# A hybrid decoder layer on eight cores: the mixer's chunks in another order, its input weights loaded at another pace

## What was changed

The order of chunks in the lists FIRST, MIXED and MAIN is another. The two column blocks of the chunk ("a", 2) are projected around the sum of squares, VectorE takes two gates and then two products, and of the six weight loads that were issued together one is issued at that place; the others follow in the main loop, at most two at a time.

```diff
-FIRST = [("g", 0), ("a", 0), ("g", 1), ("a", 1), ("g", 2)]
-MAIN = [("x", 7), ("x", 6), ("cv", 0), ("g", 3), ("ln", 0), ("a", 3), ("cv", 1), ("x", 5), ("ln", 1), ("pm", 3), ("g", 4),
-        ("cv", 2), ("a", 4), ("ln", 2), ("x", 4), ("cv", 3), ("g", 5), ("ln", 3), ("pm", 2), ("a", 5), ("cv", 4), ("g", 6),
-        ("ln", 4), ("a", 6), ("cv", 5), ("x", 3), ("ln", 5), ("g", 7), ("cv", 6), ("a", 7), ("ln", 6), ("x", 2), ("x", 1),
-        ("x", 0), ("cv", 7), ("pm", 1), ("pm", 0), ("ln", 7)]
+FIRST = [("g", 0), ("g", 1), ("a", 0), ("a", 1), ("g", 2)]
+MAIN = [("x", 7), ("g", 3), ("x", 6), ("cv", 0), ("a", 3), ("ln", 0), ("g", 4), ("cv", 1), ("a", 4), ("ln", 1), ("x", 5),
+        ("cv", 2), ("g", 5), ("ln", 2), ("a", 5), ("cv", 3), ("x", 4), ("ln", 3), ("g", 6), ("pm", 3), ("cv", 4), ("a", 6),
+        ("ln", 4), ("x", 3), ("cv", 5), ("g", 7), ("ln", 5), ("a", 7), ("pm", 2), ("cv", 6), ("x", 2), ("ln", 6), ("x", 1),
+        ("cv", 7), ("x", 0), ("ln", 7), ("pm", 1), ("pm", 0)]
...
-MIXED = [("a", 2, 0), ("g", 0, 2), ("a", 2, 1), ("a", 0, 2), ("g", 1, 2), ("a", 1, 2), ("g", 2, 2), ("a", 2, 2)]
+MIXED = [("g", 0, 2), ("g", 1, 2), ("a", 0, 2), ("a", 1, 2), ("g", 2, 2), ("a", 2, 2)]
...
+        unit(("a", 2, 0), "dve")
         unit(("ss", 0, 1), "act")
+        unit(("a", 2, 1), "dve")
         unit(("ss", 0, 2), "act")
...
-            for n in range(6):
-                load_w(NR + n)
-            n = 6
+            n = 1
+            load_w(NR)
+            done_chunks = 6
             for kind, j in MAIN:
...
                 if kind in "gax":
-                    load_w(NR + n)
-                    n += 1
+                    done_chunks += 1
+                    for _ in range(2):
+                        if n < done_chunks:
+                            load_w(NR + n)
+                            n += 1
...
+            slot = weights(5)
+            proj(("a", 2, 0), slot, 0)
             sum_squares(0, 1, ACCA, 34)
+            proj(("a", 2, 1), slot, 1)
             sum_squares(0, 2, ACCA, 34)
-            slot = weights(5)
...
-            for j in range(2):
-                gate(j, 0)
-                glu(j, 0)
+            gate(0, 0)
+            gate(1, 0)
+            glu(0, 0)
+            glu(1, 0)
             prepare_last()
             prepare(1, XS1, s_x1, 17)
-            for j in range(2):
-                gate(j, 1)
-                glu(j, 1)
+            gate(0, 1)
+            gate(1, 1)
+            glu(0, 1)
+            glu(1, 1)
             gate(2, 1)
+            glu(2, 0)
+            glu(2, 1)
```

## The computation

```python
def mixer(h, conv_hist, pool_hist, pos0, w_in, w_dw, b_dw, ln_g, ln_b, w_pool, pool_scale, w_out):
    proj = jnp.einsum('btd,de->bte', h, w_in)
    a = proj[..., :C_CONV]
    gate = proj[..., C_CONV:2 * C_CONV]
    xb = proj[..., 2 * C_CONV:]
    u = a * jax.nn.sigmoid(gate)
    u_full = jnp.concatenate([conv_hist.astype(u.dtype), u], axis=1)
    c = depthwise_causal_conv(u_full, w_dw, b_dw)
    c = jax.nn.silu(head_layernorm(c, ln_g, ln_b))
    p = multiscale_pool(pool_hist.astype(xb.dtype), xb, pos0, w_pool, pool_scale)
    y = jnp.einsum('bte,ed->btd', jnp.concatenate([c, p], axis=-1), w_out)
    ...
# the layer: x += mixer(rmsnorm(x)); x += W_down(relu(W_up(rmsnorm(x)))**2); then a last rmsnorm
```

## Where the time went without the edit

| | before |
|---|---|
| median of 3 runs | 1387.55 us (1387.15 to 1389.41) |
| profiled execution, its time | 1389.08 us |
| its span, slowest core | 1388.0 us (cores 1380.0 to 1388.0) |
| TensorE matmul busy | 1307.4 us, 94% |
| VectorE, ScalarE, GpSimd busy | 548.9, 317.4, 118.9 us |
| output projection's first matmul in the chain of waits | 292.18 us |

### One profiled run, no edit

The page is one execution under the profiler, slowest core; times in us unless marked ns, Lnnn a source line. Parts: engine busy times, 40 slices in busy tenths (PEclk is TensorE's granted clock), DMA queues, the critical chain, the costliest instruction groups (busy, mean ns, idle before and its releaser), DMA issues.

```text
span 1388.0 us, 23962 instructions; the slowest of 8 cores (1380.0 to 1388.0 us)
## 1 busy us (share of the span) xinstructions
PE 1307.4 (94%) x8791; PEld 640.5 (46%) x8946; DVE 548.9 (40%) x1017; ACT 317.4 (23%) x592; POOL 118.9 (9%) x211
## 2 busy tenths in 40 slices
PE   4969899999999999999999999999999999999992
PEld 1434344444444444444444444444444444444441
DVE  3673565634441242233134224323412422331488
ACT  4605564554432100200110110020011002002232
POOL 1221111100000000000000000000000000000000
PEclk9989999999999999999999999999999999999996
DMA  8978567677439444444444444444444444444115
GB/s 193 226 160 157 96 117 146 128 221 145 77 59 171 72 67 76 76 65 73 76 71 68 76 73 67 75 76 68 71 76 73 67 75 77 66 73 76 31 48 211
DMA packets 43392, 135.99 MB, mean 98 GB/s; under 512 B 8288, under 2 KB 10464, under 8 KB 42720
## 3 DMA queue, kind: packets, MB, share of 16 engines
q0 software_dynamic: 25488, 89.73, 40.0%
q1 hardware_dynamic: 17792, 44.73, 11.0%
HBM read 201.37 MB, written 12.11 MB: 154 GB/s over the span
## 4 chain that ended last, share of the span: by engine, by line
PE 86%; issue 3%; SPq 3%; DMA 3%; DVE 2%; ACT 1%; POOL 0%; DVEq 0%; ACTq 0%; POOLq 0%
PE psum L532 34%; PE psum L543 33%; PE psum L503 9%; PE psum L401 6%; SPq L282 3%; PE psum L458 2%; DMA arena<-arena 2%; PE psum L435 1%; DMA arena<-xs 1%; DVE arena L734 0%; DVE arena L938 0%; POOL arena L341 0%; PE psum L482 0%; DVE arena L818 0%; PE psum L408 0%
## 5 line engine op out<-in xcount | busy, mean ns | idle before, releaser
L543 PE MATMUL psum<-arena 128*128 128x512 bf16 (+1 forms) x3011 | 471.1, 316 | 5.2 <-DVE arena L900 1.4
L532 PE MATMUL psum<-arena 128*128 128x512 bf16 (+1 forms) x3015 | 470.4, 316 | 3.0
L543 PEld LDWEIGHTS psum<-arena 128*128 128x128 bf16 x3072 | 231.2, 98 | 245.1 <-issue 3.5
L900 DVE TENSOR_TENSOR arena<-psum,arena 128x512 f32<-128x512 f32 (+1 forms) x432 | 220.4, 533 | 313.2 <-PE psum L543 257.2
L532 PEld LDWEIGHTS psum<-arena 128*128 128x128 bf16 x3072 | 230.9, 98 | 242.3 <-issue 1.1
L711 ACT ACTIVATE arena<-arena 128x512 bf16<-128x512 f32 (+1 forms) x192 | 90.0, 499 | 792.1 <-DVE arena L926 792.1
L926 DVE SCALAR_TENSOR_TENSOR arena<-psum,arena 128x512 f32<-128x512 f32 (+1 forms) x192 | 97.2, 533 | 372.8 <-PE psum L532 367.5
L401 PE MATMUL psum<-arena 128*128 128x512 bf16 (+1 forms) x1043 | 166.6, 319 | 3.5 <-DVE arena L775 2.1
L401 PEld LDWEIGHTS psum<-arena 128*128 128x128 bf16 x1056 | 83.6, 98 | 85.8 <-issue 8.8
L503 PE MATMUL psum<-arena 128*128 128x512 bf16 (+1 forms) x754 | 120.3, 320 | 1.1 <-ACT arena L679 0.4
L503 PEld LDWEIGHTS psum<-arena 128*128 128x128 bf16 x768 | 58.3, 99 | 63.2 <-issue 4.4
(11 more groups left out here) (56 smaller groups left out, 385.5 us busy)
## 6 DMA issues: line engine op xcount, KB each, us to landing
arena<-w_up POOLq DMA_DIRECT2D x64, 512.0 KB, 5.2
arena<-w_down POOLq DMA_DIRECT2D x64, 512.0 KB, 5.2
arena<-arena SPq DMA_DIRECT2D x128, 100.0 KB, 3.5
arena<-w_in POOLq DMA_DIRECT2D x24, 512.0 KB, 9.5
arena<-xr SPq DMA_DIRECT2D x4, 2176.0 KB, 12.1
arena<-xs SPq DMA_DIRECT2D x16, 512.0 KB, 11.8
arena<-w_out POOLq DMA_DIRECT2D x16, 512.0 KB, 6.4
y<-arena SPq DMA_DIRECT2D x16, 512.0 KB, 3.1
```

The costliest lines, as they stand in the source:

```text
L532: ins = eng.matmul(bank(b, n), W16[slot][:, c, :], H2T[:, c, c0:c0 + n], start=(c == 0), stop=(c == 15))
L543: ins = eng.matmul(bank(b, n), lhs, AT[:, f, c0:c0 + n], start=(f == 0), stop=(f == 7))
L900: eng.tensor_tensor(out=X1[d][:, c0:c0 + n], in0=bank(b, n), in1=X1[d][:, c0:c0 + n], op=ALU.add).then_inc(s_read["dve"], 1)
```

## Timing with the edit

Change in run time: +0.41%.

The changed kernel takes 1393.49 us (median of 6 runs, 1392.11 to 1396.47), the kernel before 1387.35 us; the ratio is 1.0041 with a 95% interval of 1.0025 to 1.0056. It is slower by about 6 us. In some executions the cores of one die show a lower granted clock and the time is longer; the medians count every run, the ratios leave such executions out. The profiled execution took 1392.41 us, that of the kernel before 1389.08 us (spans of the slowest cores 1391.4 and 1388.0 us), so the traces compare two executions that lie 3.3 us apart, not 6.

A forecast was written before the change was run, and what follows sets the result against it. It took TensorE as nearly always busy in the mixer, so only waits and slowed stretches could be won: −9.6 − 2.2 − 5.6 − 2.1 + 4.3 + 4.8 = −10.4 us, from 1387.55 to about 1377 us, range 1370 to 1385 us.

The forecast's parts named there:

- the wait of 9.6 us for the copies: Mixer, first convolution: TensorE's wait for the sixteen copies of U was to go entirely, −9.6 us.
- 2.2 us of low clock: First convolution: without the wait it need not run at a lower granted clock, 3.98 instead of 6.21 us, −2.2 us.
- 2.1 us won by two gates together: Mixer, second block: two gates together bring its preparation forward, so a 2.1 us wait goes.
- 4.3 us lost to the later sum of squares: Mixer, second block: its sigmoids wait for the later sum of squares, and TensorE loses about 4.3 us once more.
- Three weight loads instead of six: First convolution: three loads run beside U's copies, one reason to take the 9.6 us wait as gone.
- Five intervals of 1.6 us (+4.8): Most later convolutions: two projections and a layer norm hide copies incompletely, 1.6 us each, five times instead of two, +4.8 us.
- The pooling product (−5.6): Mixer: moved away from the pooling chunk ahead of it, the product keeps 1 of its 6.6 us wait, 5.6 won.
- strongest way to the other side: First convolution keeps half its 9.6 us wait, pooling stall only moves, two added terms stay: near 1391 us; slower had 0.08.

## Afterwards

### Why the prediction was wrong

The prediction was a gain of 10.4 us, to 1377 us; the kernel lost about 6 us.

**The step that failed: the tail was not in the sum.** The prediction added up terms at the front and in the middle of the mixer and let each go through to the end unchanged, although the change also rewrites the last entries of the list: the projection x0 goes behind the last convolution, and the last layer norm ahead of the two last pooling products. This tail, which the prediction put at nothing without a reason, is the main cause of the measured loss. From the end of the last convolution to the first matmul of the output projection the changed kernel takes 24.4 us, 7.6 of them x0, against 8.0 us before: 8.8 us lost. With only the old tail put back the changed kernel took 1383.6 us instead of 1393.5. With only the new tail put into the old kernel, whose median is 1387.8 us, the four runs took 1397.1, 1397.4, 1412.1 and 1424.0 us. Moving nothing but that layer norm behind the pooling products gave 1383.4 us, so with x0 behind the convolution it is the layer norm's place that costs: the pooling products and ScalarE's reading of them, which the output projection waits for, queue behind the norm's statistics, and these behind VectorE's pooling of x0. Before, the same norm stood last, and its work on VectorE and ScalarE ran beside the output projection.

**The front: right in sum, not in each term.** Up to the end of the first convolution the prediction had four terms: the wait of 9.6 us for the copies and 2.2 us of low clock gone, 2.1 us won by two gates together, and 4.3 us lost to the later sum of squares; together −9.6 us. At equal work, that is with the projection counted that the changed kernel has done more by then, its slowest core is 9.4 us ahead of the slowest core before at that point. The first two hold: the first convolution begins at 102.95 us without a wait and takes 3.94 us. The wait of 2.1 us fell only to 0.8 us. The wait behind the later sum of squares measures 4.4 us, but the kernel before already had 2.1 us of that kind, so only 2.3 us came on top. That the sum is so near is partly luck. These terms are read from the traces; of them only the pace of the loads was put back by a run, and there, with six loads together again, the first convolution waited 2.9 us.

**"Three weight loads instead of six": half of it was overlooked.** The prediction took it that fewer loads beside the copies end the wait. The other loads came together a little later. GpSimd issues loads and also multiplies the sigmoids, in one program; it stood idle from 84.9 to 98.4 us for the sigmoid of the next gate, and then issued six loads between 100.8 and 104.5 us, just ahead of the copies for the second convolution, which SyncE issues from 107 us on. These landed 9.81 us after the last was issued, where the kernel before has 5.55 us. During them the loads' queue took 75% of the DMA engines' time and the copies' queue 21%, against 49% and 36% before. The second convolution waits 4.8 us for it and then takes 6.68 us instead of 3.9 on the slowest core. On core 6 of the same execution it waits 4.1 us for a gate instead, which VectorE reaches late because a small load of history, issued amid the six, took 16.5 us to land. Putting the six loads back together took away the second convolution's wait, but gave the first one 2.9 us again, and came to 1391.2 us instead of 1393.5; the ratios to the kernel before, 1.0015 (0.9994 to 1.0036) and 1.0041 (1.0025 to 1.0056), overlap, so how much of the time that pace is worth stays open. The Trainium skill, "DMA: Bandwidth & Descriptors", section "Queues, rings and completion order", says that a DMA engine takes turns between its queues packet by packet; the trace agrees in so far as both queues move packets in this stretch, 915 of loads and 768 of copies from 106 to 128 us.

**Five intervals of 1.6 us (+4.8): too small, because it left out the clock.** The prediction expected that two projections and a layer norm would not quite hide the next copies, 1.6 us each time and 8.0 us in all. The waits for copies are 7.9 us, but they are two and not five: 4.8 us at the second convolution, beside the burst, and 3.1 us at the third, which stayed at 2.9 us with the six loads put back together, so the burst does not cause it and its cause is open. The fourth, sixth, seventh and last convolution wait for no copy on the slowest core. And a convolution behind such a wait runs at a lower clock (granted 0.83 from 120 to 140 us and 0.91 from 140 to 160 us): 6.68 and 5.65 us instead of 3.9, some 4.5 us on top that the prediction counted for the first convolution alone.

**The pooling product (−5.6): its wait went, but a part of the loss came back behind it.** The product was moved away from one pooling chunk into the neighbourhood of another, and was to keep 1 of its 6.6 us of waiting; it keeps 0.9 us. But the fifth convolution, which follows it now, starts 23.0 us after the fourth ends, where two projections and a norm (16.2 us) and a pooling product (1.9 us) need 18.1 us. VectorE centres late behind the pooling of that chunk, the convolution waits 2.6 us for a gate and then takes 6.83 us. At equal work 5.8 us are lost in this stretch. In the stretch where the product stood before, from the second to the third convolution, the kernel before lost 9.5 us, 6.6 of them that wait; so some 3.7 of the 5.6 us are won. No run put the product back, so this rests on the traces alone.

With the tail mended, the rest of the change is worth 4.2 to 4.4 us, not 10.4. So even without the tail the forecast was too high by 6 us. By the traces this lies between the first and the last convolution: there the terms for the copies and the pooling product forecast +4.8 − 5.6 = −0.8 us, and at equal work the changed kernel loses 4.6 us.

The prediction's strongest way to the other side, near 1391 us, came nearer to the measured time, but by luck: it had the first convolution keep half of its wait, which is gone, and left out the tail as well. Its terms as listed (−4.8 + 4.3 + 4.8 = +4.3 us) come to 1391.9 us, or to 1389.8 us with the 2.1 us of the two gates won.

### What to carry to other kernels

When a list sets the order of all engines, follow its last entries as carefully as its first: what the next stage waits for should be issued first, and work with a long chain through VectorE and ScalarE last, where it runs beside that stage. A load paced by a program that also waits for other engines is not paced evenly; look at when it is issued, and at what transfer starts just then. A piece of work moved away from one stall can land in front of the next of the same kind, as the pooling product did. And a wait ahead of a matmul group is not priced by its length alone: look at how long the group itself takes behind it.

### What the runs showed of the hardware

An idle stretch cost more than its length. After, TensorE was busy for 7.3 of the 16 us from 280 to 296 us, the granted clock fell to 0.50, and the output projection began at 0.44 us for a matmul instead of 0.22. With the last norm moved behind the pooling products, or the whole old tail put back, the output projection began at a granted clock of 1.00 on the slowest core, and from its first matmul to the end all eight cores took 1092.9 to 1093.0 us; after the change they took 1094.3 to 1095.3 us. The kernel before is not free of this: on its slowest core the granted clock was 0.50 from 292 to 296 us, and its cores took 1092.9 to 1095.8 us. So a part of what the two mended kernels win over it lies here, not in the mixer.

Loads beside the copies stretch the copies' landing. The last copy landed 5.55 us after its issue where the kernel before issued one load beside the copies, 9.81 us behind the burst of six, and 12.96 us (before) and 13.12 us (six loads put back together) where six were issued within 4 us during the first convolution's copies.

The cores of one execution are not alike. The first matmul of the output projection comes at 288.5 to 296.2 us after the change, and the cores that start late (1, 2, 4 and 7) are those whose third convolution starts at 154 us or later, while the others have it at 151 us or earlier. That is one core of each neighbouring pair (0 and 1, 2 and 3, 4 and 5, 6 and 7). In all six executions of the changed kernel the cores of every pair differ by 4.3 to 10.5 us, and which of the two is late changes from one execution to the next; before, they differ too, by 1.2 to 7.8 us in 24 executions beside the experiments. Since the slowest core is the time, the late core of a pair sets it. Why one of each pair is late was not tried.
